# A decoder step on one core: the state powers in two parts, the mixer's end in another order

**Profile.** The page is one execution under the profiler, slowest core; times in us unless marked ns, Lnnn a source line. Parts: engine busy times, 40 slices in busy tenths (PEclk is TensorE's granted clock), DMA queues, the critical chain, the costliest instruction groups (busy, mean ns, idle before and its releaser), DMA issues. The chain is left out here.

```text
span 1466.8 us, 26297 instructions
## 1 busy us (share of the span) xinstructions
PE 1169.9 (80%) x11355; PEld 666.4 (45%) x11355; DVE 485.6 (33%) x1300; ACT 250.3 (17%) x564; POOL 186.0 (13%) x162
## 2 busy tenths in 40 slices
PE   7799987698988676877776796998988775887664
PEld 4455566344554343443433666444555442543422
DVE  3434335024243222132123384254333312223123
ACT  2010124122111010110102263132110110110102
POOL 0699962000000000000001101000000000000000
PEclk9999999898999987998977797998997997997987
DMA  7345548677999999999997305927999999999994
GB/s 264 125 144 192 205 148 277 211 328 315 427 427 426 428 426 425 426 427 427 426 428 299 131 3 215 345 114 284 426 426 427 427 428 424 426 426 426 428 427 183
DMA packets 72173, 482.83 MB, mean 329 GB/s; under 512 B 16226, under 2 KB 34274, under 8 KB 46450
## 3 DMA queue, kind: packets, MB, share of 16 engines
q1 hardware_dynamic: 68034, 468.34, 77.8%
q0 software_dynamic: 2976, 11.08, 2.0%
q10 hardware_dynamic: 1040, 1.64, 0.3%
HBM read 466.65 MB, written 14.39 MB: 328 GB/s over the span
## 5 line engine op out<-in xcount | busy, mean ns | idle before, releaser
L1872 PE MATMUL gu<-arena,xgT_e 128*32 128x256 f32 x4096 | 281.3, 427 | 113.8 <-DMA arena<-in_moe_w 97.8
L1872 PEld LDWEIGHTS gu<-arena,xgT_e 128*32 128x32 f32 x4096 | 142.6, 121 | 240.0 <-issue 91.4
L1888 PE MATMUL yps<-arena,hidT_e 128*32 128x256 f32 x2048 | 151.4, 446 | 42.5 <-DVE hidT_e L2314 34.9
L726 PE MATMUL z_ps<-win_ring,xT 128*128 128x384 f32 x384 | 134.1, 507 | 16.7 <-DMA win_ring<-in_w_in_even 8.9
L2306 DVE TENSOR_TENSOR hid_e<-gu,act_g_e 64x256 f32<-64x256 f32 x64 | 38.3, 599 | 303.9 <-ACT act_g_e L2107 302.4
L1888 PEld LDWEIGHTS yps<-arena,hidT_e 128*32 128x32 f32 x2048 | 69.9, 123 | 93.4 <-DVE hidT_e L2314 49.6
L726 PEld LDWEIGHTS z_ps<-win_ring,xT 128*128 128x128 f32 x384 | 74.8, 199 | 68.3 <-DMA win_ring<-in_w_in_even 9.3
L2107 ACT ACTIVATE act_g_e<-gu 64x256 f32<-64x256 f32 x64 | 24.1, 376 | 341.1 <-PE gu L1872 341.1
L2318 DVE COPY token_rows<-yps 32x256 f32<-32x256 f32 x64 | 26.6, 415 | 164.3 <-PE yps L1888 164.3
L2115 ACT COPY token_rows<-yps 32x256 f32<-32x256 f32 x64 | 23.4, 365 | 316.9 <-PE yps L1888 316.9
L1880 PE MATMUL hps<-ident,hid_e 32*64 32x32 f32 x1024 | 44.3, 227 | 41.5 <-DVE hid_e L2306 41.4
(11 more groups left out here) (441 smaller groups left out, 1326.1 us busy)
## 6 DMA issues: line engine op xcount, KB each, us to landing
arena<-in_moe_w SPq DMA_DIRECT2D x192, 2048.0 KB, 36.7
win_ring<-in_w_in_even SPq DMA_DIRECT2D x11, 1536.0 KB, 10.8
arena<-in_s_w_glu SPq DMA_DIRECT2D x4, 2048.0 KB, 10.6
arena<-in_w_out_even SPq DMA_DIRECT2D x4, 1536.0 KB, 12.0
scratch_s_cs<-w_cs POOLq DMA_DIRECT2D x8, 576.0 KB, 5.0
arena<-scratch_s_cs SPq DMA_DIRECT2D x1, 4608.0 KB, 15.1
scratch_s_fs<-token_rows POOLq DMA_DIRECT2D x8, 512.0 KB, 3.2
arena<-scratch_s_fs SPq DMA_DIRECT2D x1, 4096.0 KB, 37.0
```

The costliest lines, as they stand in the source:

```text
L726: last = nc.tensor.matmul(zp[:, t, n % 2, 0:NB], k.xT[:, c, P * t:P * (t + 1)], wr[:, r, c, :], start=c == 0, stop=c == KC - 1)
L1872: last = nc.tensor.matmul(out[STRIP[q], 0:WIDE], x[:, c, :], units[half][:, at:at + WIDE], start=c == 0, stop=c == KC - 1)
L1888: last = nc.tensor.matmul(yps[STRIP[q], 0:WIDE], hidT[:, j, :], w2[:, at:at + WIDE], start=j == 0, stop=j == 3)
```

**Timings so far.**

| what | us |
|---|---|
| median of 3 runs (lowest, highest) | 1471.03 (1469.1, 1472.31) |
| the profiled execution's own time | 1468.94 |
| its span | 1466.8 |
| PE busy | 1169.9 (80% of the span) |
| DVE, ACT, POOL busy | 485.6, 250.3, 186.0 |
| TensorE clock granted, mean over the span | 0.892 |

**Computes.**

```python
# layer 0, per token group (prompt: no past; sample: 256 past tokens in pages, state s0)
z = rms(x) @ w_in                                   # 1024 -> 4608: q, k, v | q_r, k_r, v_r, g
o_a = softmax(q k^T / 8 + mask) v                   # 8 heads of 64, own and past tokens
att = (q_r k_r^T) * dmat                            # retention, 8 heads of 64 x 128
o_r = att v_r + (q_r * dq) @ s0
s_new = s0 * dc + (k_r * dk)^T v_r                  # an output (ret_prompt, ret_sample)
o_r = o_r * rsqrt(mean(o_r ** 2) + eps) * silu(g)
h = x + concat(o_a, o_r) @ w_out
# layer 1, constants of the S5 state, 64 groups of 64 states
ab = exp(lam * dt)                                  # complex; its powers 1 to 8 are what the kernel needs
```

**Patch.**

- `S5Weights.vector` becomes a generator with a pause ahead of its wait for ACT's Sin. DVE runs the part up to the pause ahead of its wait for the squares, the rest at the old place.
- In the input projection DVE does the step of slot (n, 2) ahead of copying out or rotating the sample products.
- In the mixer, the copy into big moves to the beginning of tile 2 (with the wait for POOL's zeroes), the copies into qb into tile 2, ahead of DVE's wait for the state part.
- The store of the states moves from SP's queue to ACT's, in two halves, behind the probabilities of the second and of the third pair. SP no longer waits for it; ACT does at its end.
- The root is taken behind the third pair's probabilities, and a tiny Exp behind it brings Exp's table back. DVE forms the root's input ahead of `place(1)`, and multiplies by the root ahead of the last `place`.
- SP no longer waits for the last mixed rows in the mixer. Their semaphore outlives it, and PE waits for it ahead of group 6 of the transposes.

```diff
@@ S5Weights.vector
         exp("mag", v["x"])
+        yield
         dve.wait_ge(self.e2, 2)
...
         dve.sem_inc(self.ready, 1)
+        yield
@@ in_proj_phases, DVE
+                small_state = weights.vector(dve)
+                next(small_state)
                 dve.wait_ge(squares, TILES)
...
-                weights.vector(dve)
+                next(small_state)
                 dve.wait_ge(tables, 48)
...
                     if n % 2:
+                        step((n, 2))
                         dve.wait_ge(done[2], n // 2 + 1)
...
-                        step((n, 2))
@@ even_mixer_phase, SP
-                                     ).then_inc(S["s_loaded"], 16)
+                                     ).then_inc(k.attended, 16)
...
-                sp.wait_ge(S["ss_new"], NSEQ)
-                sp.dma_start(k.o["ret_sample"][0].rearrange("n h d e -> n (h d) e")
-                             .rearrange("n (c p) e -> p n c e", p=P), ss[:]).then_inc(S["ss_stored"], 16)
                 for i, m in enumerate(PAIR_ORDER):
                     attention_leaves(i, m)
-                sp.wait_ge(S["s_loaded"], 32 * PAIRS)
-                sp.wait_ge(S["ss_stored"], 16)
                 sp.wait_ge(S["x_back"], 32)
@@ even_mixer_phase, ACT
+                def ss_leaves(half):
+                    n = slice(NSEQ // 2 * half, NSEQ // 2 * (half + 1))
+                    act.wait_ge(S["ss_new"], NSEQ // 2 * (half + 1))
+                    act.dma_start(k.o["ret_sample"][0].rearrange("n h d e -> n (h d) e")
+                                  .rearrange("n (c p) e -> p n c e", p=P)[:, n], ss[:, n]).then_inc(S["ss_stored"], 16)
+
...
                 for i in range(1, PAIRS):
                     probs(i)
                     probs_copy(i)
-                act.wait_ge(S["osq"], 1)
-                nc.scalar.activation(nrm2[:], nrm[:], ACT.Sqrt).then_inc(S["root"], 1)
+                    if i < 3:
+                        ss_leaves(i - 1)
+                    if i == 2:
+                        act.wait_ge(S["osq"], 1)
+                        nc.scalar.activation(nrm2[:], nrm[:], ACT.Sqrt).then_inc(S["root"], 1)
+                        nc.scalar.activation(ahead[:], heads[:, 0:1], ACT.Exp)
                 act.wait_ge(S["st_stored"], 16)
+                act.wait_ge(S["ss_stored"], 32)
@@ even_mixer_phase, DVE
                 def sample_queries():
-                    dve.wait_ge(S["zeroed"], 2)
...
                 for t in range(TILES):
-                    if t == 1:
-                        sample_queries()
+                    if t == 2:
+                        dve.wait_ge(S["zeroed"], 2)
                         own.do(V.tensor_copy(big[:].rearrange("p (n x) -> p n x", x=264)[:, :, 0:256]
...
                     else:
+                        if t == 2:
+                            sample_queries()
                         dve.wait_ge(S["ocross"], t)
...
                 softmax_in(2)
-                place(1)
                 dve.wait_ge(S["squared"], TILES)
                 own.do(V.tensor_scalar(nrm2[:], nrm2[:], 1.0 / DV, EPS, ALU.mult, ALU.add))
                 V.reciprocal(nrm[:], nrm2[:]).then_inc(S["osq"], 1)
+                place(1)
                 place(2)
                 softmax_in(3)
-                place(3)
...
                     own.inc(V.tensor_tensor(o, o, nrm2[0:r, t].unsqueeze(2).broadcast_to([r, H, DV]), ALU.mult))
+                place(PAIRS - 1)
@@ out_proj_phase, PE
                     if m >= 2:
                         pe.wait_ge(copied, m - 1)
+                    if m == 6:
+                        pe.wait_ge(*attended)
```

More of the change, by code:

```diff
@@ L175, in lasting_semaphores @@
         self.w5_raw = [sem(f"w5_raw{b}") for b in range(2)]
+        self.attended = sem("attended")
         self.w5_out = [sem("w5_" + n) for n in ("fs_out", "cs_out", "a8_out")]
@@ L964, in even_mixer_phase @@
         sml = sb("sml", [P, 3, PAIRS])
+        ahead = sb("ahead", [P, 1])
         msk = tmp[:, 0:512].rearrange("p (a b) -> p a b", a=2)
@@ L975, in even_mixer_phase @@
             "att decayed ocross orr kd state st_copied st_final st_stored kvm qm "
-            "qb s_scores s_scaled s_probs ps_turned ps_copied s_pv s_out s_stored s_loaded "
+            "qb s_scores s_scaled s_probs ps_turned ps_copied s_pv s_out s_stored "
             "s_masked o_ready squares osq root osil gated squared zeroed ss_stored actown").split()}
@@ L1333, in _, with out_proj_phase @@
                     own.inc(V.tensor_tensor(o, o, nrm2[0:r, t].unsqueeze(2).broadcast_to([r, H, DV]), ALU.mult))
-def out_proj_phase(k, mix, wo, behind, last_units, place, route):
+                place(PAIRS - 1)
+    return k.attended, 32 * PAIRS
+def out_proj_phase(k, mix, wo, behind, last_units, place, route, attended):
     nc = k.nc
@@ L2919, in program @@
                     in_proj_phases(k, z, ins["norm1"][0], mix, qt, load_tables, place.all[:, TILES * MIX_W:])
-                even_mixer_phase(k, z, mix, qt, tables, tables_ready, place.all[:, TILES * MIX_W:])
+                attended = even_mixer_phase(k, z, mix, qt, tables, tables_ready, place.all[:, TILES * MIX_W:])
             route = moe_route(k, memory, 0)
@@ L2933, in late @@
                     ring.load(sp, unit)
-            out_proj_phase(k, mix, wo, early, late, place, route)
+            out_proj_phase(k, mix, wo, early, late, place, route, attended)
             with k.phase():
```

**Estimate beforehand.** Expert phases wait for weights requested only after the output projection begins, so PE's earlier waits count. 8.0 + 3.6 + 2.5 + 6.9 - 0.2 = 20.8 off 1468.94 gives 1448.1; the median, 2.1 higher, 1450.2; range 1445 to 1459.

**Outcome.** The edit saved 1.1% of the run time.

The changed kernel takes **1453.74 us** (median of 4 executions, 1450.33 to 1457.45), the kernel before 1470.19 beside it: ratio 0.989, 95% interval 0.9872 to 0.9909, 16.45 us faster. The forecast was 1450.2 in a range of 1445 to 1459. In a later set of executions it took 1454.67 (6 executions) against 1469.09. Its profiled execution took 1455.78, with a span of 1453.7.

A forecast was written before the change was run, and what follows sets the result against it.

The forecast's parts named there:

- the table's -0.2: Output projection's start: its opening Sqrt must load its own table, at most 1.28 us, mostly hidden; forecast -0.2 us.
- Part 1: Input projection: powers split, first half ahead of the squares, so DVE's second half and POOL's chain come earlier; 8.0 us.
- Part 2: Input projection: softmax step ahead of the sample rotation, so PE no longer waits for the first probabilities; 3.6 us.
- The wait goes, and so does what follows it: Input projection: scores taken up 4.6 us earlier remove PE's 2.7 us wait and the slow tile after it; 3.6 us.
- what follows it: Input projection: the tile after the probabilities' wait, 6.35 us against 5.43, returns to normal; 0.9 us.
- Part 3: Mixer: query copies and copy into big moved from ahead of tile 1's decay; 3.6 less 1.1, net 2.5 us.
- I take 3.09 again: Mixer: DVE's product L1261 beside POOL's products was assumed to take its earlier 3.09 us again.
- near 4.0: Mixer: by the skill page's lock rule L1261 waits for one POOL product, 1.1 us, gain nearer 4.0; not adopted.
- Part 4: Mixer's end: store off SP's queue, root and products earlier, so PE's first transpose comes earlier; 6.9 us, bounds 1.4 and 8.7.
- the landing of the first rows: Mixer's end: first attention rows back at 254.5, between 252.7 at the earliest and 259.99 as today.
- the store is still in the way: Rival, mixer's end: store bytes delay first rows to 259.99 from any queue, gain there 1.4, time 1455.7; chance 0.16.
- slack forecast 0.8: Mixer's end: ACT's added issue, table loads and activations take 3.5 us, ending near 251.1, ahead of pair 3's Exp; 0.8 us spare.

The follow-up runs named there:

- part 2 undone: Changed kernel, but the sample products are copied out ahead of the step again in the input projection; 1455.64 us.
- part 1 undone: Changed kernel, but DVE runs the powers in one piece behind the roots again; 1463.13 us.
- Scores in PSUM: Changed kernel, but the prompt attention's masked scores stay in PSUM, so the subtraction L819 reads one operand there; 1449.46 us.
- big by ACT: Changed kernel, but the copy into big is on ACT, between the squares of tiles 0 and 1, instead of on DVE; 1460.25 us.
- no store: Changed kernel without the two halves of the sample states' store, that output left out; 1451.19 us.
- part 3 undone: Changed kernel, but both query copies and the copy into big stand ahead of tile 1's decay again; 1453.18 us.

**Why the prediction was right, and where it was off.**

The direction, the range and the mechanism held: PE was gated by waits ahead of the output projection, they shrank, and the later phases kept most of it. At the first transpose the forecast had 21.0 us (its sum of 20.8 without the table's -0.2), the trace 17.7. Read at PE's starts (the mixer's with part 2 undone, the mixer's in the changed kernel, L1104, the first transpose, each against the one before it), the four parts gave 9.5, 0.4, 3.1 and 4.7 for a forecast of 8.0, 3.6, 2.5 and 6.9.

**Part 1** gave more. With it alone in the input projection (part 2 undone) the mixer starts at 196.83 against 206.31: 9.5. Behind its wait for POOL PE is 7.4 us earlier (79.87 against 87.32); that is POOL's chain, as the forecast has it (8.0). From there to the mixer it takes 117.0 us instead of 119.0, and no term foresaw these 2 us. Most of them are the tile that took 6.35 behind the wait for the probabilities and takes 5.33, and a later wait of 0.56 for ACT. The tile is not quicker by a shorter wait: it stands behind 2.98 us there, behind 2.66 before; what differs is the granted clock between 110 and 120 us, 0.83 before and 1.00 there. The two profiles with the powers in one piece (the kernel before, part 1 undone) have 119.0, the ten with part 1 and the scores in SBUF 116.4 to 117.0, so it is hardly chance, but what ties it to the part is open. That the sum came as near as 3.3 us owes 1.5 to this surplus, and that is luck.

**Part 2** is the step that failed: "The wait goes, and so does what follows it." The scores did start at once, but the step's third instruction, L819, took 4.58 us where the forecast took it as short, and the wait fell only to 1.44. Started earlier, the subtraction waits longer, since it gets in at the same pause of POOL's stream: in the changed kernel at 107.30, in its second profile, where it began 0.9 us earlier and took 5.39, at 107.24, with the part undone at 107.72 with POOL's stream 0.4 later. The kernel before had the same (113.92, 1.25 us, POOL's product behind the pause at 114.69). POOL's products were in the trace of before, and the earlier trace rows had shown such a case at L1261; the argument was applied in part 3 and not here. "Scores in PSUM" shows the cause and gives what was forecast for the wait: with it the mixer starts 196.83 - 193.97 = 2.9 earlier than with part 2 undone, for a bound of 2.7 to 3.6. The 0.9 for "what follows it" was a misreading, since the slow tile of the earlier trace rows goes even where the wait stays (part 1).

**Part 3** came out near its size (3.1) by other shares. "I take 3.09 again" was wrong, L1272 took 0.68; the copy into big took 2.60 instead of 0.91; the query copies, forecast at no cost, ran beside POOL for 4.91 us in all and cost PE 0.3; and in place of the waits stands one for the pages (1.3), which bounds any further gain here, as "big by ACT" shows. (In the second profile the state part took 5.26 us instead of 3.72, and PE came to the pages 21.8 us behind the mixer's start without a wait: the bound is that close.) The Trainium skill's page "SBUF — State Buffer", section "SBUF: two separate sides", by which the gain was to be near 4.0, names the right condition: with two operands in SBUF L819 waited (4.58), with one in PSUM it did not (0.69). Its rule that the pair is held for one instruction does not fit: L819, begun within POOL's product at 102.08, was still waiting when the next had begun at 104.40, and ended only at 107.30, past the pause ahead of the third.

**Part 4** gave 4.7 in the trace, and undoing it costs 5.1 in time. The mis-sized term is the landing of the first rows, put at 254.5; in the same frame (13.0 earlier at L1104) they came at 243.54 + 13.0 = 256.5. About half of the store was said to compete; "no store" prices what did at 2.6 us on the rows, and 3.5 at the first transpose. So the rival "the store is still in the way" was right in kind, and it took 2.2 of the 5.5 us by which it differed from the forecast. The other steps of part 4 held: ACT's issues took 0.40 and 0.38, it waited 0.78 us for DVE ahead of the last pair's Exp (slack forecast 0.8), DVE's three products ended ahead of the last placing, and no SP issue behind the residual was over 1 us in the mixer.

**The end.** From 17.7 at the first transpose the product's start kept 17.3 (259.26; the forecast -0.2 was -0.4). Of the 17.8 at the first request, the medians show 16.5 and 14.4. Over the twelve profiles other than "big by ACT" the gain at the requests is 17.1 in the mean, that of the medians 16.0 (with it 17.1 and 15.4), and the time between the phases' first requests lies between 631.5 and 640.7, whatever the gain, with 635.4 before: in the mean, what is won is kept but for 1 to 2 us, while single executions of the changed kernel lie up to 7 us apart (1450.33 to 1457.45). That the changed kernel's own two profiles lie at the upper end, 640.7 and 638.8, is not explained by any run.

**What to carry to other kernels.**

A wait is not removed by starting the waiting chain earlier until every instruction of that chain has been laid beside what the other engines run at its new time; here one subtraction with both operands in SBUF could only get in at a pause of GpSimd's stream, so that starting it earlier gained nothing, and keeping one operand in PSUM gave the gain back. Moving a store to another queue frees the queue but not the DMA engines: move it also in time, into a stretch where they have less to do, and keep small rows that something waits for ahead of bulk loads. Read what a part is worth at the start of the next bound stage, since single executions of this kernel scatter by more than most of its parts, and lay the granted clock beside what you read: one tile took 6.35 us at 0.83 and 5.33 at 1.00.

**What was not expected of the hardware.**

- A subtraction of DVE with both operands in SBUF can wait through two POOL products in a row, not through one: 4.58 us in the changed kernel, 5.39 in its second profile, 4.93 (twice the columns) with part 1 undone, each ending just past a pause in POOL's stream; the POOL product behind the pause is itself longer (2.72 and 3.24 where 2.37 is usual).
- The first 32 KB of attention rows were in the scratch 1.5 us after issue with little else under way, 3.3 beside the store, 6.4 behind the residual, and 9.0 behind the residual and beside the store.
- The same 128 matmuls of the state part L1089, behind the same wait of 3.40, took 3.72 us in the changed kernel's first profile and 5.26 in its second. Between 210 and 220 us the granted clock was 1.00 in the one, 2.4 GHz throughout, and 0.83 in the other, part of it at 1.2 GHz: the same kernel, two executions.
- L1272, both operands in SBUF, began at 203.34 beside POOL's products and took 0.68; with part 3 undone it began later beside the same products and took 3.09. The trace shows this much: the quick one began 0.06 us ahead of POOL's next product, and that product took 1.52 where the eight take 1.03 in the median; the slow one began 0.5 us into a product and ended in POOL's last one, which took 1.48. So one of the two engines waits for the other each time; why DVE stayed out over two ends of products in between is open.
